# Expert weights on two hardware queues: down weights issued by ScalarE, gate/up weights by SyncE

## What was changed

SyncE keeps the refills of the gate/up buffers only. The refills of the down buffers, for all experts from the fifth on, are issued by ScalarE, in a new stage of its staggered loop: in the step in which TensorE works on pack s+2 as its gate/up product, right after ScalarE's read of the hidden rows of pack s+1, it waits for the down products of pack s (`down` at 2s+2) and issues the loads of the one or two experts whose buffers that frees. The first four experts' loads stay where they were. Buffers, sizes and the waits of the readers are the same.

```diff
@@ -1923,16 +1923,9 @@
                 load_gate_up(e)
                 sp.wait_ge(gate_up, s + 2)
                 load_gate_up(e + 1)
-                sp.wait_ge(down, 2 * s + 2)
-                load_down(e)
                 sp.wait_ge(gate_up, s + 3)
                 load_gate_up(e + 2)
                 load_gate_up(e + 3)
-                sp.wait_ge(down, 2 * s + 4)
-                load_down(e + 1)
-                sp.wait_ge(down, 2 * s + 6)
-                load_down(e + 2)
-                load_down(e + 3)
             if loaded:
                 sp.wait_ge(down, 2 * PACKS)
                 for j in range(2):
@@ -2046,7 +2039,14 @@
                     act.wait_ge(stored[j], (e - j) * 8)
                 nc.scalar.copy(result[j][:, 0:512], ps[:, 4 + 2 * j, :]).then_inc(down_act, 1)
 
-            staggered(act, PACKS, [(2, read_hidden), (1, do_silu), (0, read_rows), (2, read_down)], 2, loop=False)
+            def load_next_down(s, _):
+                if s + 3 < PACKS:
+                    act.wait_ge(down, 2 * s + 2)
+                    quad, m = s // 3 + 1, s % 3
+                    for e in ((0,), (1,), (2, 3))[m]:
+                        act.dma_start(w_dn[e][:], ins["w_down"][quad * QUAD + e]).then_inc(w_dn_in[e], 16)
+
+            staggered(act, PACKS, [(2, read_hidden), (3, load_next_down), (1, do_silu), (0, read_rows), (2, read_down)], 2, loop=False)
             if loaded:
                 last.scalar(act)
```

## The computation

```python
def hierarchical_moe(x, ...):
    ...
    for g in range(N_GROUPS):
        wg = (comb * (gsel == g)[:, None].astype(jnp.float32)).astype(xt.dtype)
        hg = jax.nn.silu(jnp.einsum('td,edf->tef', xt, w_expert_gate[g])) * \
            jnp.einsum('td,edf->tef', xt, w_expert_up[g])
        out = out + jnp.einsum('tef,efd->td', hg * wg[:, :, None], w_expert_down[g])
```

## Where the time went without the edit

| what | value |
|---|---|
| median of 3 runs | 1438.73 us (1435.58 to 1439.35) |
| profiled execution | 1435.39 us, its span 1433.8 us |
| PE busy over the span | 1346.2 us (94%) |
| ACT busy over the span | 292.6 us (20%) |
| experts' loop, from the first gate/up product to the last down product | about 1095 to 1384 us |
| mean granted TensorE clock | 0.976 |

### Its profile

One profiled execution on the slowest core, in us unless ns is written; L12 is line 12 of the kernel. 1 busy time (PEld: TensorE's weight loads), 2 busy tenths in 40 slices (PEclk: granted clock), 3 DMA queues, 4 the chain that ended last, 5 costly groups with the idle time before them and its releaser, 6 DMA issues. The chain is left out here.

```text
span 1433.8 us, 19143 instructions
## 1 busy us (share of the span) xinstructions
PE 1346.2 (94%) x6667; PEld 688.7 (48%) x6667; DVE 693.1 (48%) x1635; ACT 292.6 (20%) x633; POOL 282.5 (20%) x319
## 2 busy tenths in 40 slices
PE   8999999899999999999899989999964999999995
PEld 2444444344456666666577656544432333333321
DVE  0211122388898888996265943555561111111126
ACT  0100122222231111111356420011110111111115
POOL 3122000023330000010134400144441111111113
PEclk9999999999999999999999999999986999999998
DMA  9311002220022111110132329911116899999936
GB/s 320 93 56 53 16 16 75 75 64 0 0 96 76 67 67 67 66 66 31 40 91 67 126 77 340 385 34 30 30 30 216 333 404 409 405 413 411 409 140 277
DMA packets 70028, 213.99 MB, mean 149 GB/s; under 512 B 15900, under 2 KB 41628, under 8 KB 59579
## 3 DMA queue, kind: packets, MB, share of 16 engines
q1 hardware_dynamic: 55978, 184.61, 34.4%
q0 software_dynamic: 12688, 27.76, 5.7%
q10 hardware_dynamic: 1280, 0.53, 0.2%
HBM read 186.34 MB, written 34.65 MB: 154 GB/s over the span
## 5 line engine op out<-in xcount | busy, mean ns | idle before, releaser
L257 PE MATMUL ps_mixer<-front,x_all 128*128 128x512 f32 (+1 forms) x448 | 182.1, 562 | 1.7 <-ACT wi L402 1.7
L947 DVE TENSOR_SCALAR_CACHE_REDUCE front<-score,bound 128x384 bf16<-128x384 f32 (+2 forms) x198 | 174.0, 940 | 0.4 <-DVE bound L969 0.3
L1980 PE MATMUL main_ps_experts<-w_gate_up,w_o 128*32 128x512 f32 (+1 forms) x1024 | 171.0, 599 | 1.6 <-DVE w_o L2069 1.6
L257 PEld LDWEIGHTS ps_mixer<-front,x_all 128*128 128x128 f32 x448 | 83.8, 191 | 92.8 <-issue 82.3
L1620 PE MATMUL ps_merge<-w_o,mergedT 128*128 128x512 f32 x256 | 117.7, 602 | 0.0
L775 PE MATMUL ps_mixer<-x_all,front 128*128 128x344 f32 x384 | 114.4, 453 | 0.0
L775 PE MATMUL ps_mixer<-x_all,w_gate 128*128 128x344 f32 x384 | 113.3, 453 | 0.0
L1980 PE MATMUL main_ps_experts<-w_a,w_o 128*64 128x512 f32 (+1 forms) x256 | 113.1, 594 | 0.0
L2074 DVE TENSOR_TENSOR w_o<-w_o,main_ps_experts 128x256 f32<-128x256 f32 x24 | 10.1, 421 | 173.1 <-ACT w_o L2035 173.1
L775 PEld LDWEIGHTS ps_mixer<-x_all,w_gate 128*128 128x128 f32 x384 | 72.7, 190 | 37.5
L775 PEld LDWEIGHTS ps_mixer<-x_all,front 128*128 128x128 f32 x384 | 72.6, 190 | 37.1
(11 more groups left out here) (317 smaller groups left out, 1838.7 us busy)
## 6 DMA issues: line engine op xcount, KB each, us to landing
w_gate_up<-in_w_gate_up SPq DMA_DIRECT2D x24, 2048.0 KB, 14.9
w_down<-in_w_down SPq DMA_DIRECT2D x24, 1024.0 KB, 12.7
w_a<-in_w_gate_up SPq DMA_DIRECT2D x8, 2048.0 KB, 11.0
gates<-in_w_down SPq DMA_DIRECT2D x8, 1024.0 KB, 6.5
front<-in_w_qkvi SPq DMA_DIRECT2D x7, 930.0 KB, 15.8
w_gate_up<-pair_out SPq DMA_DIRECT2D x6, 1024.0 KB, 9.9
w_gate<-in_w_gate SPq DMA_DIRECT2D x4, 1280.0 KB, 6.3
front<-in_w_gate SPq DMA_DIRECT2D x4, 1280.0 KB, 5.9
```

Source lines behind the costliest of these rows:

```text
L257: mm = nc.tensor.matmul(ps[:, g % 2, 0:c1 - c0], x_all[:, k, t * P:(t + 1) * P], w[:, k, c0:c1], start=(k == 0), stop=(k == KC - 1))
L947: V.tensor_scalar(waste[0:n, at - width:at], s, column(bound, g), None, compare, ALU.add, accum_out=column(number, g)).then_inc(taken, 1)
L1980: mm = nc.tensor.matmul(ps[c0:c1, GU, :], rowsT[j][:, k, c0:c1], w_gu[b][:, k, :], start=(k == 0), stop=(k == KC - 1))
```

## Timing with the edit

New time over old: 1.0071, so slower.

| | before | after |
|---|---|---|
| median | 1437.65 us (8 runs) | 1446.68 us (8 runs) |
| profiled execution's span | 1433.8 us | 1444.9 us |
| granted TensorE clock, mean | 0.976 | 0.971 |

The ratio is 1.0071, 95% interval 1.0058 to 1.0085: slower by about 9 us. (The eight runs of the kernel before include the three whose median the prediction started from. A ratio here is an estimate from all runs of both kernels, and not the quotient of the two medians.)

What follows compares the result with a forecast made beforehand. The prediction took TensorE, busy throughout the experts' loop, as the bound, with the DMA engines near balance. With 0 us removed and 0 added on the path, it forecast 1438.0 us, range 1433 to 1446 (faster 0.05, same 0.81, slower 0.14).

Steps and rivals of the forecast that it cites:

- TensorE sets the time and nothing moves on its path: sum 0: Experts' loop: TensorE is busy for all 35.90 us of three packs; 0 us removed, 0 added on the path.
- this very case: Row gather in the experts' loop lands 5 us later, TensorE waits about 2 us in 20 packs: near 1479 us; slower 0.14.
- no load ends a wait of TensorE yet: Experts' loop: DMA engines are as full as TensorE (share 0.98 to 1.00), yet TensorE waits for no load.
- The earlier gate/up load also clears the engines earlier: A quad's first gate/up load goes out some 5.5 us earlier and clears the engines earlier, making a late gather less likely.
- Margin for the gate/up loads: A quad's second gate/up load, wanted in 17.0 us, lands in a median of 15.2; that margin should grow, saving no time.
- fit in its idle time: ScalarE issues its one or two down loads within 6.66 us of idle time before L2035.

## Looking back

### Why the prediction was wrong: the row gather lost its turns to a second hardware queue

- **Main cause.** The change put 1 MB down loads on a second hardware queue that is full at the same time as the first. GpSimd's row gather, the transfer that fetches the 128 token rows of a pack (one step of the experts' loop) from DRAM, shares the 16 DMA engines with both. Its median time from issue to landing went from 13.2 to 16.5 us and the longest from 15.8 to 19.1, while in the kernel before TensorE wants its rows 16.4 us after its issue. TensorE's matmuls, without a gap before, waited for it about once in three packs, six waits of 7.6 us together in the profile after. The same six times three packs took 8.0 us more (223.60 us against 215.56); the medians differ by 9.0 us (1446.68 against 1437.65; ratio 1.0071, 1.0058 to 1.0085). With the down loads on the second queue and the gate/up loads issued as in the kernel before, so that hardly anything but the queue differed, the kernel took 1.0125 of the time before (1.0092 to 1.0158).
- **"TensorE sets the time and nothing moves on its path: sum 0"** named the bound rightly and left out a term: the step that failed is the delay of the row gather, which the sum put at nothing. The gather was not on the path, but it was nearest to it: 15.8 us of 16.4 at worst, a margin of 0.6 us. With the second hardware queue it landed 3.3 us later in the median. The prediction had worked out this very case, and set it aside with a chance of 14%. It also said that no load ends a wait of TensorE yet. No matmul waited in the loop for a transfer, but TensorE's weight loads had waited 0.8 us each for the gathers of 15.5 and 15.8 us, a sign that the margin was used up. Issuing the gather ahead of GpSimd's scatter of a finished pack's results, with both hardware queues kept, gave it 22 us and brought the time back to 1.0009 of the kernel before (0.9994 to 1.0025), though the slowest gather took 20.2 us.
- **The size given to that case**, 5 us later landing, 2 us of wait in each of 20 packs and 1479 us, some 40 us in all, was five times too large against the 8.0 us measured. Only two of three gathers took longer (17.3, 17.1, then 7.6 us). The first made TensorE wait 0.9 us; the second, issued at 1260.5 us, was there at 1277.6, and TensorE, already put back by the first, came to its rows at 1277.9. So after the start of the loop three packs lose about 0.9 us, not 6. (The quick third is the work of the earlier gate/up load: with that load early on one queue alone every third gather landed in 7 to 9 us too, and with two queues and the load at its old time in 10 to 13.)
- **"The earlier gate/up load also clears the engines earlier"**, the reason for thinking that case unlikely, is true and too small. The kernel before with only the first gate/up load of every three packs moved forward by 5.5 us, on its one queue, had a gather median of 11.1 us instead of 13.2 and the time 1.0001 (0.9986 to 1.0015). With two queues and the early load taken away, the time was 1.0125 (1.0092 to 1.0158). So within the change the early issue gave back some 0.5%, and the second queue cost about 1.2%; the 0.5% is loosely known, as the intervals of 1.0071 and 1.0125 (four runs) only just stay apart, at 1.0085 and 1.0092.
- **Margin for the gate/up loads**: the prediction saw it grow. The median to landing of the same loads in the loop went from 15.3 to 15.0 us, but the longest from 17.6 to 18.1, so no clear growth is shown. None of these loads ended a wait of a matmul in the loop, before or after, so their margin was worth nothing either way.
- **ScalarE**: its DMA issues (0.33 to 0.45 us each) fit in its idle time, as predicted; its busy time is 292.6 us in both profiles.
- **Turns go by packet, not by byte.** In a stretch of 3 us of the changed kernel in which both hardware queues were full, they moved 50 packets of 16 KB rows and 48 of 8 KB rows: equal turns, unequal bytes (0.82 and 0.39 MB). With the gate/up rows cut from 16 to 8 KB per packet, bytes per load and queues unchanged, the gathers' median fell from 16.5 to 12.3 us and the time was 1.0000 (0.9984 to 1.0015). The Trainium skill, "DMA: Bandwidth & Descriptors", section "Queues, rings and completion order", says that each DMA engine goes round the queues that have work for it, a packet at a time. By that rule the runs agree: what counted was the number of full queues and the length of one packet of each.
- **The second queue moved no more bytes.** In a stretch of 35.9 us two queues moved 397 GB/s against 406 on one, and with the waits removed the same 410 (108 us). The Trainium skill, "DMA: Bandwidth & Descriptors", section "Issuing engines are not separate DMA queues", says that issuing from several engines only saves the time on the sequencer. With that the two numbers agree.

### What to carry to other kernels

Before moving loads to another queue, list every transfer that shares the DMA engines with them and the margin of each: the time from its issue to when it is wanted, less its longest time to landing. The smallest margin decides, and it may belong to a small transfer that nobody touched. Here such a transfer was protected by an earlier issue (ahead of a store on its own queue: ratio 1.0009), by one full hardware queue beside it instead of two, or by shorter rows in the bulk loads (ratio 1.0000).

### What the runs showed of the hardware that was not expected

- Halving the rows of a bulk load (8 instead of 16 KB per packet, 7,013 packets instead of 3,400 on its queue in 220 us) cost no bandwidth that shows (409 GB/s in 1213 to 1321 us, 410 in the kernel before) and made the gather beside it 4.2 us quicker in the median (16.5 to 12.3).
- With two hardware queues and the gate/up loads at their old times, DMA engines that were busy for 95% of a stretch delivered two of three gathers in 17 to 19 us, more than with 100% and one hardware queue (at most 15.8 us): the time to landing followed the queues that were full at that moment and the length of their rows, not the busy share.
- Two full hardware queues moved equal numbers of packets, 50 and 48 in 3 us, though the rows of one were 16 KB and of the other 8 KB.
